# Head of an eight-core decoder step: weight loads split over two queues, and new orders of the engines' work

### What does this kernel compute?

```python
u = _rmsnorm(x, g_mix)                    # head: sum of squares of each row of x, and scaling
z = u @ w_in + b_in
q, k, v, xb, yb = jnp.split(z, [Q_END, K_END, V_END, X_END], axis=-1)   # xb (512 columns): head
attn = sliding_window_attention_with_sinks(q, k, v)
xc, nconv = _causal_conv(xb, conv_prefix, conv_w, conv_b)
r  = sigmoid(block_diag(xc, w_a, b_a)); ig = sigmoid(block_diag(xc, w_i, b_i))
a  = exp(-8 * r * softplus(-lam));      h[t] = a[t] * h[t-1] + sqrt(1 - a[t]**2) * ig[t] * xc[t]
mix = concat([attn, h * gelu(yb)])
h  = x + mix @ w_out + b_out
gate, up = split(_rmsnorm(h, g_ffn) @ w_ffn_in)          # hidden 2816
y  = _rmsnorm(h + (silu(gate) * up) @ w_ffn_out, g_final)
```

### What does the change do?

The small vectors (`vec`) and the last four of the eight `wx` pieces are issued by SyncE, the vectors first and the pieces between those of `x`; ScalarE issues the first four. The row loads begin when the fourth piece of `wx` has landed, not the second, and `ident` is issued ahead of them. Seven dummy products run where nine did. The orders of calls on all engines are permuted: `along(0)` stands ahead of `x_step(0, 7)`, the splits of `wx` stand earlier among the tiles of `x` and the rows, `setup_2` stands behind the first block. VectorE waits for the constants ahead of its first softmax. No computation is added or left out but the two dummies.

```diff
@@ -51,12 +51,13 @@
 SMP = OWN + TAIL
 LENS = [BLK] * NFULL + [REST, GAP]
 Y_DVE = ((0, 1), (1, 3), (3, 6))
-WARM = 9
+WARM = 7
 RING_S = 6
 XC = 4
 XH = 8
 HEAD_PARTS = tuple((i, i + 1) for i in range(8))
-HEAD_BUSY = 1
+HEAD_BUSY = 3
+WX_ACT = 4
 PAIRS = ((0, 2), (2, 4), (4, 6), (6, 8))
 X_PARTS = (HEAD_PARTS, PAIRS, PAIRS)
 RING = 3
@@ -432,6 +433,11 @@
 
         @block.sync
         def _(sp):
+            sp.dma_start(vec[:, :], vecs).then_inc(vec_in, 16)
+
+            def load_wx(j):
+                lo, hi = HEAD_PARTS[j]
+                sp.dma_start(raw_a[:, lo * BLK:hi * BLK], wx[:, lo * BLK:hi * BLK]).then_inc(wx_in[j], 16)
             def load_unit(n):
                 k, before = ring_slot(n)
                 if before is not None and before < N_SPLIT:
@@ -464,24 +470,28 @@
             load_x(0, 2)
             load_x(0, 3)
             load_x(0, 4)
+            load_wx(4)
             load_x(0, 5)
+            load_wx(5)
             load_x(0, 6)
+            load_wx(6)
             load_x(0, 7)
+            load_wx(7)
             load_x(1, 0)
             load_x(1, 1)
             load_x(1, 2)
             load_x(1, 3)
             load_x(2, 0)
-            load_last(0)
             load_x(2, 1)
             load_x(2, 2)
+            load_last(0)
             load_unit(0)
             load_last(1)
             load_unit(1)
             load_last(2)
-            load_last(3)
             load_x(2, 3)
             load_unit(2)
+            load_last(3)
             load_unit(3)
             load_unit(4)
             load_unit(5)
@@ -565,15 +575,15 @@
                 pool.wait_ge(xz_done, LC * 5)
                 pool.dma_start(hT[:, :, :], xl[:, :, REST:LASTW]).then_inc(res_in, 16)
 
+            load_ident()
             load_rows(0)
             load_rows(1)
             load_rows(2)
             load_rows(3)
-            load_ident()
             load_rows(4)
             load_rows(5)
+            load_gates()
             load_rows(6)
-            load_gates()
             load_rows(7)
             load_rows(8)
             load_rows(9)
@@ -799,18 +809,18 @@
             x_step(0, 4)
             x_step(0, 5)
             x_step(0, 6)
+            along(0)
             x_step(0, 7)
-            along(0)
             x_step(1, 0)
             x_step(1, 1)
             x_step(1, 2)
+            gates(0)
             x_step(1, 3)
-            gates(0)
             x_step(1, 4)
-            along(1)
             gates(1)
             x_step(1, 5)
             x_step(1, 6)
+            along(1)
             gates(2)
             x_step(1, 7)
             gates(3)
...
@@ -849,8 +859,8 @@
             x_step(4, 7)
             gates(11)
             in_unit(0)
+            in_unit(1)
             gates(12)
-            in_unit(1)
             in_unit(2)
             gates(13)
             scores(0)
...
@@ -938,8 +948,7 @@
         def _(act):
             A = nc.scalar.activation
             chain = Chain(act, act_chain)
-            act.dma_start(vec[:, :], vecs).then_inc(vec_in, 16)
-            for j, (lo, hi) in enumerate(HEAD_PARTS):
+            for j, (lo, hi) in enumerate(HEAD_PARTS[:WX_ACT]):
                 c = slice(lo * BLK, hi * BLK)
                 act.dma_start(raw_a[:, c], wx[:, c]).then_inc(wx_in[j], 16)
 
@@ -1121,72 +1130,72 @@
             A(std_x[:, 0:1], eps_t[:, :], ACT.Exp)
             act.wait_ge(vec_in, 16)
 
+            split_wx(0)
+            split_wx(1)
             x_tile(0)
+            split_wx(2)
             x_tile(1)
-            split_wx(0)
+            split_wx(3)
             x_tile(2)
-            split_wx(1)
-            split_wx(2)
-            split_wx(3)
+            lam_exp()
             x_tile(3)
-            lam_exp()
             split_wx(4)
+            split_wx(5)
             x_tile(4)
-            split_wx(5)
+            rows(0)
+            rows(1)
             x_tile(5)
-            rows(0)
             x_tile(6)
-            rows(1)
+            rows(2)
             split_wx(6)
+            rows(3)
             x_tile(7)
-            rows(2)
...
@@ -1443,6 +1452,8 @@
 
             def softmax_1(s):
                 qb, jp = s % 2, s // 2
+                if s == 0:
+                    dve.wait_ge(const_in, 16 * len(CONSTS))
                 dve.wait_ge(sc_done, s + 1)
                 if s >= 2:
                     dve.wait_ge(pT_done, 2 * (s - 1))
@@ -1596,14 +1607,13 @@
             dve.wait_ge(vec_in, 16)
             setup_1()
             split_wx(0)
+            split_wx(1)
             x_tile(0)
+            split_wx(2)
+            split_wx(3)
             x_tile(1)
             x_tile(2)
-            split_wx(1)
-            split_wx(2)
-            split_wx(3)
             x_tile(3)
-            setup_2()
             x_tile(4)
             split_wx(4)
             x_tile(5)
@@ -1611,38 +1621,39 @@
             split_wx(6)
             x_tile(6)
             x_tile(7)
+            rstds(0)
             split_wx(7)
-            rstds(0)
+            z_block(0)
             x_tile(8)
-            z_block(0)
             x_tile(9)
             tap(0)
+            taps(0, 1)
+            tap(1)
             x_tile(10)
+            taps(0, 2)
+            taps(0, 3)
+            taps(1, 1)
             x_tile(11)
-            taps(0, 1)
-            x_tile(12)
...
```

More of the change, by code:

```diff
@@ L820, in _ @@
             x_step(2, 2)
+            along(3)
             x_step(2, 3)
@@ L823, in _ @@
             x_step(2, 4)
-            along(3)
-            gates(6)
             x_step(2, 5)
             x_step(2, 6)
+            gates(6)
             along(2)
@@ L830, in _ @@
             x_step(3, 0)
+            x_step(3, 1)
             gates(7)
-            x_step(3, 1)
             x_step(3, 2)
@@ L835, in _ @@
             x_step(3, 4)
+            gates(8)
             x_step(3, 5)
@@ L838, in _ @@
             x_step(3, 7)
-            gates(8)
             x_step(4, 0)
@@ L842, in _ @@
             x_step(4, 2)
+            x_step(4, 3)
             gates(9)
-            x_step(4, 3)
             x_step(4, 4)
@@ L862, in _ @@
             in_unit(5)
+            smp_scores()
             probs_T(0, 0)
-            smp_scores()
             gates(16)
-            probs_T(0, 1)
             in_unit(6)
             gates(17)
+            probs_T(0, 1)
+            scores(2)
+            gates(18)
             probs_T(1, 0)
-            scores(2)
+            in_unit(7)
             values_T()
             probs_T(1, 1)
-            gates(18)
-            in_unit(7)
             gates(19)
+            scores(3)
             smp_probs_T()
-            scores(3)
             attend(0)
@@ L882, in _ @@
             in_unit(9)
+            attend(1)
             probs_T(2, 1)
-            attend(1)
+            attend(2)
             probs_T(3, 0)
-            attend(2)
+            out_unit(0, 0, 2)
             probs_T(3, 1)
-            out_unit(0, 0, 2)
             out_unit(1, 0, 2)
@@ L893, in _ @@
             out_unit(0, 2, 4)
+            out_unit(1, 2, 4)
+            out_unit(3, 2, 4)
+            out_unit(0, 4, 8)
             out_unit(2, 2, 4)
-            out_unit(1, 2, 4)
-            out_unit(0, 4, 8)
             out_unit(1, 4, 8)
             out_unit(2, 4, 8)
-            out_unit(3, 2, 4)
             out_unit(3, 4, 8)
@@ L1122, in _ @@
             act.wait_ge(vec_in, 16)
+            split_wx(0)
+            split_wx(1)
             x_tile(0)
+            split_wx(2)
             x_tile(1)
-            split_wx(0)
+            split_wx(3)
             x_tile(2)
-            split_wx(1)
-            split_wx(2)
-            split_wx(3)
+            lam_exp()
             x_tile(3)
-            lam_exp()
             split_wx(4)
+            split_wx(5)
             x_tile(4)
-            split_wx(5)
+            rows(0)
+            rows(1)
             x_tile(5)
-            rows(0)
             x_tile(6)
-            rows(1)
+            rows(2)
             split_wx(6)
+            rows(3)
             x_tile(7)
-            rows(2)
+            stds(0)
             split_wx(7)
-            rows(3)
-            stds(0)
+            rows(4)
+            keep_along(0)
+            rows(5)
             x_tile(8)
-            keep_along(0)
-            rows(4)
             x_tile(9)
@@ L1151, in _ @@
             x_tile(11)
-            rows(5)
+            rows(6)
             x_tile(12)
             x_tile(13)
+            rows(7)
             x_tile(14)
+            stds(1)
+            decay(0)
             x_tile(15)
+            rows(8)
             x_tile(16)
             x_tile(17)
[L1159 to L1162, removed]
             x_tile(18)
-            rows(8)
-            decay(1)
             x_tile(19)
@@ L1168, in _ @@
             x_tile(20)
+            decay(1)
             x_tile(21)
+            rows(10)
             keep_along(1)
             decay(2)
-            rows(10)
+            rows(11)
             decay(3)
```

(175 more changed lines are left out.)

### Where does the old version spend its time?

How to read it: one execution, slowest core, us unless ns; L and a number is a source line. 1 busy time by engine, 2 the same in 40 slices (tenths; PEclk the granted TensorE clock), 3 DMA queues, 4 the chain that set the end, 5 groups by cost and what they waited for, 6 DMA issues and landing times.

```text
span 423.6 us, 6920 instructions; the slowest of 8 cores (419.0 to 423.6 us)
## 1 busy us (share of the span) xinstructions
PE 402.2 (95%) x2674; PEld 354.2 (84%) x2674; DVE 311.7 (74%) x598; ACT 262.0 (62%) x451; POOL 21.2 (5%) x45
## 2 busy tenths in 40 slices
PE   8787999999999999998999999999999999999990
PEld 3666776777996886776999999999999999999990
DVE  2825968999999978789998777777777766555314
ACT  2537869999857789999777444544544545444301
POOL 0300100150000001000000000000000000000001
PEclk9999999999999999999999999999999999999997
DMA  7996599340003423229883665555455456552002
GB/s 173 320 278 184 190 278 343 134 140 0 2 1 86 119 95 117 69 91 272 268 233 123 201 198 196 165 188 186 173 191 193 160 160 226 180 183 96 2 0 101
DMA packets 20448, 66.85 MB, mean 158 GB/s; under 512 B 2668, under 2 KB 2828, under 8 KB 20416
## 3 DMA queue, kind: packets, MB, share of 16 engines
q1 hardware_dynamic: 15840, 53.52, 40.3%
q0 software_dynamic: 3280, 10.75, 7.9%
q10 hardware_dynamic: 1296, 2.15, 1.8%
HBM read 65.19 MB, written 1.34 MB: 157 GB/s over the span
## 4 chain that ended last, share of the span: by engine, by line
PE 65%; ACT 13%; DMA 11%; DVE 8%; issue 1%; DVEq 0%; ACTq 0%; POOL 0%; SPq 0%
PE bank L608 19%; PE bank L609 19%; PE bank L610 19%; DMA row<-in_x_tok 4%; PE bank L685 4%; PE bank L646 3%; DMA raw_b<-in_xh 2%; DMA xrow<-in_x_tok 2%; DMA raw_a<-in_wx 2%; ACT s_p L1070 2%; ACT s_p L1077 1%; DVE x_lo L1327 1%; DVE qq L1430 1%; ACT xrow L956 1%; ACT qq L1042 1%
## 5 line engine op out<-in xcount | busy, mean ns | idle before, releaser
L979 ACT ACTIVATE w_hi<-w_raw 128x1024 fp32r<-128x1024 f32 (+1 forms) x76 | 78.8, 1036 | 86.5 <-PE bank L610 86.5
L1320 DVE TENSOR_TENSOR w_lo<-w_raw,w_hi 128x1024 fp32r<-128x1024 f32 (+1 forms) x76 | 90.5, 1191 | 14.8 <-ACT w_hi L979 14.8
L608 PE MATMUL bank<-u_hi,w_hi 128*128 128x260 f32 x352 | 99.7, 283 | 0.4 <-DVE u_lo L1809 0.3
L609 PE MATMUL bank<-u_lo,w_hi 128*128 128x260 f32 x352 | 99.4, 282 | 0.0
L610 PE MATMUL bank<-u_hi,w_lo 128*128 128x260 f32 x352 | 99.3, 282 | 0.0
L608 PEld LDWEIGHTS bank<-u_hi,w_hi 128*128 128x128 f32 x352 | 66.2, 188 | 0.9 <-DVE u_lo L1809 0.8
L608 PE MATMUL bank<-x_hi,wx_hi 128*128 128x512 f32 (+2 forms) x160 | 60.3, 377 | 6.5 <-DVE x_lo L1327 4.9
L610 PEld LDWEIGHTS bank<-u_hi,w_lo 128*128 128x128 f32 x352 | 66.3, 188 | 0.0
L609 PEld LDWEIGHTS bank<-u_lo,w_hi 128*128 128x128 f32 x352 | 66.1, 188 | 0.0
L609 PE MATMUL bank<-x_lo,wx_hi 128*128 128x512 f32 (+2 forms) x160 | 55.8, 349 | 0.0
L610 PE MATMUL bank<-x_hi,wx_lo 128*128 128x512 f32 (+2 forms) x160 | 55.6, 348 | 0.0
(11 more groups left out here) (223 smaller groups left out, 666.7 us busy)
## 6 DMA issues: line engine op xcount, KB each, us to landing
w_raw<-in_units SPq DMA_DIRECT2D x70, 512.0 KB, 4.5
w_raw<-in_units SPq DMA_DIRECT2D x16, 448.0 KB, 4.0
xrow<-in_x_tok POOLq DMA_DIRECT2D x12, 512.0 KB, 6.2
xo<-in_xl SPq DMA_DIRECT2D x4, 516.0 KB, 17.4
raw_b<-in_xh SPq DMA_DIRECT2D x8, 256.0 KB, 10.5
raw_a<-in_wx ACTq DMA_DIRECT2D x8, 256.0 KB, 12.0
row<-in_x_tok POOLq DMA_DIRECT2D x4, 512.0 KB, 18.7
raw_a<-in_xh SPq DMA_DIRECT2D x4, 512.0 KB, 13.9
```

The costliest lines, as they stand in the source:

```text
L608: MM(out, wh, xh, start=first, stop=False)
L609: MM(out, wh, xl, start=False, stop=False)
L979: A(dst[:, 0:m], raw(n)[:, 0:m], ACT.Copy).then_inc(whi_ready, 1)
L1320: TT(dst[:, 0:m], raw(n)[:, 0:m], hi[:, 0:m], ALU.subtract).then_inc(w_ready, 1)
```

### What were the times without the change?

| | |
|---|---|
| device time, three runs | 425.64, 426.58 and 475.55 us (median 426.58) |
| time of the profiled execution | 425.74 us |
| its span on the slowest core (the cores: 419.0 to 423.6) | 423.6 us |
| busy: PE, weight load, DVE, ACT, POOL | 402.2, 354.2, 311.7, 262.0, 21.2 us |
| mean granted TensorE clock of the cores | 0.986 to 0.993 |
| loads: queue of SyncE, of GpSimd, of ScalarE | 53.52, 10.75, 2.15 MB |

### What did the forecast say?

The prediction took TensorE to bound the kernel, PE busy for 402.2 of 423.6 us. Gains of 1.4 + 0.8 + 0.3 = 2.5 us from runs near 426.0 gave 423.5 us, range 419.5 to 427.5.

### Faster or slower?

Slower: a run takes 0.94% more time than it did.

The changed kernel takes 430.94 us in the median of four runs (428.63 to 432.58). Its ratio to the kernel before is 1.0094, with a 95% interval of 1.0061 to 1.0127: slower by about 4 us. (The ratio compares fast runs alone; two runs of the kernel before, of 447.75 and 475.55 us, were slow and are left out.) The profiled execution took 431.01 us; its slowest core, core 3, has a span of 428.8 us, and the eight cores lie between 421.4 and 428.8 (mean 424.5, before 421.1).

A forecast was written before the change was run, and what follows sets the result against it.

The forecast's parts named there:

- PE idle time of the first 45 us is what can be won: First 45 us on TensorE: the change can win idle time there, including waits of 2.7 us and 1.6 us.
- half of the wait behind the row comes back, 1.4 us: TensorE's second wait for x_lo, 2.7 us, behind ScalarE's wait for a row load: half was expected back, 1.4 us.
- an earlier landing gives 0.3 us at most at the first product: First product, now behind two wx splits on ScalarE and VectorE: earlier landing of data wins at most 0.3 us.
- `along(0)` ahead of step 7, the last of the block, gives 0.8 us at the scaling: Scaling of the first block: rinv is ready when the banks finish, winning about 0.8 of a 1.6 us wait.
- with seven dummies the gap before the first product grows to about 3.6 us,: Before the first product: dummies end 1.7 us earlier, so the gap grows from 2.17 to about 3.6 us.
- the later orders count for nothing: Later VectorE and ScalarE work, under a nearly full PE: reordering was counted as no gain, only widening the range.
- The strongest way to the other side: First block: late row delays x_tile(5) and the sixth step some 6 us, lower clock adds 2 us; about 430.5 us.

### Why was the prediction wrong?

The prediction was 423.5 us, a gain of 2.5; the changed kernel is 0.94% slower (95% interval 0.61 to 1.27%), about 431 us.

**The main cause.** ScalarE squares rows 0 and 1 ahead of `x_tile(5)`, its rounding of the sixth piece of `x`, and the second of these rows lands only at 27.0 us in the mean of the cores, 29.95 on the slowest, where the DMA engines are full. TensorE's sixth step waits for that rounding, 5.4 us on the slowest core, and runs on there at half the clock. On seven of the eight cores it starts 3.32 us after the landing of the second row, and on the other 3.88. In the mean it starts 4.0 us later than before (30.4 instead of 26.4), which is the size of the whole loss; 3.2 us of that are its wait. Putting only these two calls ahead of `x_tile(5)` in the kernel before made that kernel 0.70% slower (0.47 to 0.94%), with the sixth step 3.32 us after the landing on all eight cores. The kernel before with the new loads alone was 0.26% slower (-0.04 to 0.56%). Holding back the loads that share the DMA engines with the rows, with nothing else altered, left the changed kernel 0.35% slower (-0.01 to 0.71%) instead of 0.94 (0.61 to 1.27%).

**With the loads of before.** The changed kernel with the loads of before stayed 0.86% slower, but not by this wait alone. The sixth step's gap is 0.8 us there in the mean. The first product comes at 13.45 us, 3.6 us after the last dummy, and the first step runs at half the clock on seven of eight cores. So that time does not single out the place of the rows.

**The premise: PE idle time of the first 45 us is what can be won.** The place was right, the sign not. In the mean of the eight cores, the stretch from the first split product to the first of the second block grew by 6.2 us (26.2 to 32.4), against 2.2 us won ahead of it; all that follows the first block changed by 0.6 us at most.

**The step: half of the wait behind the row comes back, 1.4 us.** This step failed. It took the later issue of the rows as room for `wx`, and weighed the new place of rows 0 and 1 too lightly. The second row was issued 2.5 us later in the mean of the cores and landed 1.3 us later (27.0 instead of 25.7); on the slowest core it took 16.1 us, against the 17.7 on the slowest core of the kernel before. Where the kernel before had six steps of the first block ahead of that row, the changed one has five. The gaps behind a row grew from 0.7 to 3.1 us in the mean of the cores, and to 7.4 on one of them.

**The step: an earlier landing gives 0.3 us at most at the first product.** The size was off, the net of 0.3 us right by luck. The first product came at 10.15 in the mean, 2.2 us earlier; neither the new loads alone (13.13) nor the new orders with seven dummies alone (13.45) brought that. But on VectorE `x_tile(1)`, which the second step needs, stands behind `split_wx(3)`, and so behind the landing of the fourth `wx` piece, at 13.0 us on the slowest core. On all eight cores the second step starts 2.1 us after that landing; it waited 1.9 us in the mean, and 2.4 on the slowest core. An early first step was turned into a gap behind it.

**The step: `along(0)` ahead of step 7, the last of the block, gives 0.8 us at the scaling.** Mis-sized: 0.2. The gap between the blocks went from 2.89 to 2.70 us (both with the 0.8 to 0.9 us of along in it). The wait for the scaled bank, 1.6 us before, became a wait for `x_lo` of 1.7, since `z_block(0)` now stands ahead of `x_tile(8)` on VectorE. When `along(0)` was put back behind step 7 and the squares of all four rows behind the splits of the first block, the kernel was 1.76% slower than before (1.12 to 2.40%): `x_tile(8)`, the first of the second block, stands behind the sixth row, which landed at 38.5 us in the mean instead of 34.8.

**The step: with seven dummies the gap before the first product grows to about 3.6 us,** which in the prediction's case for the other side lowers the clock for the first step. The dummies ended 1.4 us earlier in the mean, but the gap did not come. On the slowest core the first split product starts 0.33 us after the last dummy, and the first step runs at a granted clock of 1.00. The clock fell to half later, behind the waits ahead of the second and the sixth step: 0.54 from 15.1 to 18.8 us and 0.51 from 33.3 to 39.3. In the mean of the cores about nine products of the first block ran at the lower level, and none before; at 0.43 instead of 0.23 us each that is some 1.9 us. In the changed kernel with the loads of before this step did come true: a gap of 3.6 us in the mean, and half the clock in the first step of seven cores. The Trainium skill, "TensorE: Matmul & The Clock Gate", Part 1 on the HAM clock gate, gives two levels, 1.2 and 2.4 GHz, of which an idle engine is at the lower, and 426.7 ns from start to start for 512 columns at 1.2 GHz. The trace agrees: 0.43 us, and stretches at about 0.5 and at 1.00.

**The step: the later orders count for nothing.** Right: the stretch from the second block to the input units became 0.6 us shorter, and the rest was the same to 0.03 us.

**The strongest way to the other side.** The prediction described it and put it at 430.5 us: a row load landing at 31.5, a sixth step at 33, a wait of some 6 us against 2.7, and 2 us for a lower clock in the first step. On the slowest core the row landed at 29.95, the sixth step started at 33.26, and the wait was 5.4. The lower clock came elsewhere, behind the second wait (2.8 us over 14 products) and behind the one ahead of the second step (1.7 over nine). The time was 430.94. The wait behind the row was read rightly there; that the sum comes so near is partly luck, as it had neither the earlier start nor the wait ahead of the second step. This mechanism should have been the likeliest case, as the rows of before held all of it: a row that lands at 29.5, a step that could start at 26.7, and a call that now stands between them.

**Why the rows land no earlier.** The DMA share is 0.92 to 1.06 on all eight cores in each quarter of the 6 to 30 us of the changed kernel, so it counts which bytes share the engines. The second block's loads wait only for `wx` splits; these are done sooner, and in the mean of the cores the first of them went out at 11.9 us instead of 14.3, ahead of the rows. With these loads held back until the rows had landed, the second row landed at 25.2 us instead of 27.0 in the mean. The median from issue to landing of the four rows fell from 16.8 to 9.8 us on the core that had been the slowest, by less on others (12.9 to 12.4, 18.2 to 14.6), and rose on one (12.4 to 15.1). The Trainium skill, "DMA: Bandwidth & Descriptors", "Queues, rings and completion order", says that each DMA engine takes turns between the queues that have work for it. The run with the loads held back agrees, by the 25.2 and 27.0 us in the mean, though not on the core where the rows became later.

**What stays open.** The changed kernel with these two row squares alone put back was not run; when all four were put behind the splits, the wait moved to `along(0)`, and the kernel was no faster (1.34% slower than before, 0.81 to 1.86%). Whether the split queues cost anything by themselves is not settled: 0.26%, with an interval that just includes zero. Which gaps bring the clock down is not clear either: one core ran eight products at half the clock after a gap of 2.0 us, another none in spite of a gap of 3.2. Nine dummies in the changed kernel were not tried.

### What carries over to other kernels?

With the DMA engines full, a load landed here when the bytes beside it allowed, not when its issue suggested: take the landing time of the trace, and ask for each call that moves which step of the bounding engine now stands behind that landing. Moving two calls of ScalarE ahead of another cost 0.7% here without one instruction more. An earlier first step wins nothing when the data of the second come no sooner; it moves the wait behind the first step. And an order that was laid out as a whole is not repaired by putting back one of its parts: two such repairs each put another step behind another landing row, and neither made the kernel faster (1.34 and 1.76% slower than before), so a suspected call is tested better by putting it into the undisturbed kernel. A time alone does not name its cause: the changed kernel with the loads of before was as slow as the changed one, but mostly for its late first step at half the clock.

### What did the runs show that was not expected?

A gap ahead of a step can cost more than its length. On the slowest core of the changed kernel two waits of 2.4 and 5.4 us were followed by nine and fourteen products at half the clock. These took 3.75 and 6.05 us, where 0.23 us each would be 2.1 and 3.2: 4.5 us on top of the 7.8 of the waits. Not every wait did this: products at half the clock followed four of the eight waits ahead of the second step, and four of the six long ones ahead of the sixth.

Finishing the `wx` splits sooner can make the rows later. With the row squares behind the splits on ScalarE, the third load of the second block went out at 20 to 23 us instead of 28 to 34, beside the rows. The fourth row then landed at 33.6 us in the mean of the cores instead of 31.7, and took 23.1 us from issue to landing on the slowest core, against 18.3 on the slowest of the changed kernel and 21.9 on another. That the sooner loads are the reason is argued from their times: holding them back brought the rows of the changed kernel earlier, but it was not tried with this edit.
